# Order of the first loads and of the first modulated tiles: x tiles 0 and 1 before ctx tile 0

## What was changed

The first modulation unit and the first 256 KB of u's weights are loaded ahead of ctx. On TensorE, ScalarE and VectorE the order becomes: x tile 0, ctx's squares, x tile 1, ctx tile 0, ctx tile 1, and then tiles 2 to 7 as before. VectorE and ScalarE square ctx after the first modulation instead of ahead of it. `discretise` moves from behind modulation 1 to behind modulation 2, the first of the three steps of `state_powers` to between the norms and the modulation of tile 3, and the later S5 steps one tile later each. ScalarE's two Sin follow the row copy of unit 2 instead of unit 1. The columns of squares go to other PSUM places.

```diff
--- before.py
+++ after.py
@@ -61,7 +61,7 @@
 CTX_SQUARES = ((0, 4), (1, 2, 5, 6), (3, 7))
 ROW_BANKS = (4, 5)
 SPREAD_BANK = (7, 6)
-COLUMN_BANK = (2, 3)
+COLUMN_BANK = 3
 PRODUCT_BANK = {1: 4, 2: 5, 3: 6, 5: 7, 7: 3, 6: 0, 4: 1, 8: 2}
 
 
@@ -283,6 +283,14 @@
         LATE_UNITS = 16
         block = ctx.enter_context(nc.Block())
 
+        def by_use(k, v):
+
+            return 2 * (k + 1) - v if k > 1 else 3 + k - 2 * v
+
+        def square_column(v):
+
+            return (bank[SPREAD_BANK[0]][:, TOK:], bank[COLUMN_BANK][:, :])[v]
+
         def ring_ready(pe, u):
 
             pe.wait_ge(s_ring[u % RING], 16 * (u // RING + 1))
@@ -291,9 +299,9 @@
         @block.sync
         def _(sp):
             sp.dma_start(x_region[:, :], x_t).then_inc(s_x, 16)
-            sp.dma_start(ctx_region[:, :], ctx_t).then_inc(s_ctx, 16)
             sp.dma_start(early[0], early_w[0]).then_inc(s_early[0], 16)
             sp.dma_start(ring[:, U_INU, 0:512], ring_w[U_INU][:, 0:512]).then_inc(s_u0, 16)
+            sp.dma_start(ctx_region[:, :], ctx_t).then_inc(s_ctx, 16)
             sp.dma_start(early[1], early_w[1]).then_inc(s_early[1], 16)
             sp.dma_start(ring[:, U_INU, 512:UNIT], ring_w[U_INU][:, 512:UNIT]).then_inc(s_ring[U_INU], 16)
             sp.dma_start(early[2], early_w[2]).then_inc(s_early[2], 16)
@@ -417,7 +425,7 @@
             def square_columns(v):
 
                 for h in range(2):
-                    mx = pe.matmul(bank[COLUMN_BANK[v]][:, h:h + 1], square_part[v][:, h * P:(h + 1) * P], par("pick")[:, 0:1], start=True, stop=True)
+                    mx = pe.matmul(square_column(v)[:, h:h + 1], square_part[v][:, h * P:(h + 1) * P], par("pick")[:, 0:1], start=True, stop=True)
                 mx.then_inc(s_sq_used, 1)
 
             def spread(v):
@@ -428,15 +436,17 @@
                 pe.wait_ge(s_sqx[k % 2], k // 2 + 1)
                 mx = partial_squares(bank[6], k, TOK)
             mx.then_inc(s_part, 1)
-            for k in (1, 2, 0, 3, 5, 6, 4, 7):
-                by = next(e for e in range(3) if k in CTX_SQUARES[e])
-                pe.wait_ge(s_sqc[by], CTX_SQUARES[by].index(k) + 1)
-                mx = partial_squares(bank[7], k, 0)
-                if k == 3:
-                    pe.wait_ge(s_pk, 16)
-                    pe.wait_ge(s_partsb, 1)
-                    square_columns(1)
-            mx.then_inc(s_part, 1)
+            pe.wait_ge(s_pk, 16)
+            pe.wait_ge(s_partsb, 1)
+            square_columns(1)
+
+            def ctx_squares_summed():
+
+                for k in (1, 2, 0, 3, 5, 6, 4, 7):
+                    by = next(e for e in range(3) if k in CTX_SQUARES[e])
+                    pe.wait_ge(s_sqc[by], CTX_SQUARES[by].index(k) + 1)
+                    mx = partial_squares(bank[7], k, 0)
+                mx.then_inc(s_part, 1)
 
             pe.wait_ge(s_csilu, 1)
 
@@ -468,14 +478,13 @@
 
             def u_of_tile(k, v):
 
-                pe.wait_ge(s_h, 2 * (k + 1) - v)
+                pe.wait_ge(s_h, by_use(k, v))
                 for m in range(KS):
                     if k == 0 and v == 1 and m == 0:
                         pe.wait_ge(s_u0, 16)
                     elif k in (1, 4) and v == 1 and m == 0:
                         ring_ready(pe, U_INU + k // 4)
-                    elif k == 0 and v == 1 and m == COLUMN_BANK[0]:
-                        pe.wait_ge(s_std, 2)
+                    elif k == 1 and v == 1 and m == KS // 2:
                         pe.wait_ge(s_rdiag, 2)
                         spread(0)
                     cols = slice(v * TOK, (v + 1) * TOK)
@@ -488,20 +497,25 @@
             pe.wait_ge(s_rdiag, 1)
             spread(1)
             first_pick(0)
-            pe.wait_ge(s_partsb, 2)
-            square_columns(0)
             filler(0, 2)
             u_of_tile(0, 1)
             first_rows(1)
+            ctx_squares_summed()
+            first_pick(1)
+            pe.wait_ge(s_partsb, 2)
+            square_columns(0)
+            u_of_tile(1, 1)
+            first_rows(2)
             u_of_tile(0, 0)
-            first_pick(1)
-            first_rows(2)
-            u_of_tile(1, 1)
             first_pick(2)
+            u_of_tile(1, 0)
             first_rows(3)
-            u_of_tile(1, 0)
+            u_of_tile(2, 1)
             first_pick(3)
-            for k in range(2, KD):
+            first_rows(4)
+            u_of_tile(2, 0)
+            first_pick(4)
+            for k in range(3, KD):
                 u_of_tile(k, 1)
                 if k + 2 < KD:
                     first_rows(k + 2)
@@ -806,38 +820,40 @@
             act.wait_ge(s_cpad, 1)
             act.activation(c_silu.rearrange("p k v -> p v k"), pk_sb[:, 0:2 * KD].rearrange("p (v k) -> p v k", v=2),
                            ACT.Silu).then_inc(s_csilu, 1)
+            preload_sqrt()
+
+            def token_roots(v):
+
+                act.wait_ge(s_sq_used, 2 - v)
+                act.activation(rcol[:, 2 * v:2 * v + 2], square_column(v)[:, 0:2], ACT.Sqrt, scale=1.0 / D, bias=EPS).then_inc(s_std, 1)
+
+            def first_rows(k):
+                act.wait_ge(s_ada_ps, k + 1)
+                act.activation(rows1[:, k % 2, :], bank[ROW_BANKS[k % 2]][:, 0:2 * P], ACT.Copy).then_inc(s_rows, 1)
+
+            def modulated(k, v):
+
+                act.wait_ge(s_scale1, k + 1)
+                act.wait_ge(s_norm, by_use(k, v))
+                part = h_all[:, k, v * TOK:(v + 1) * TOK]
+                act.activation(part, part, ACT.Identity, scale=scale1[:, k, 1 - v:2 - v], bias=mod1[:, k, 0, 1 - v:2 - v]).then_inc(s_h, 1)
+
+            token_roots(1)
+            first_rows(0)
+            modulated(0, 1)
             act.wait_ge(s_ctx, 16)
             for k in CTX_SQUARES[0]:
                 act.activation(h_all[:, k, 0:TOK], ctx_sb[:, k, :], ACT.Square).then_inc(s_sqc[0], 1)
-
-            preload_sqrt()
-
-            def token_roots(v):
-
-                act.wait_ge(s_sq_used, 2 - v)
-                act.activation(rcol[:, 2 * v:2 * v + 2], bank[COLUMN_BANK[v]][:, 0:2], ACT.Sqrt, scale=1.0 / D, bias=EPS).then_inc(s_std, 1)
-
-            def first_rows(k):
-                act.wait_ge(s_ada_ps, k + 1)
-                act.activation(rows1[:, k % 2, :], bank[ROW_BANKS[k % 2]][:, 0:2 * P], ACT.Copy).then_inc(s_rows, 1)
-
-            def modulated(k, v):
-
-                act.wait_ge(s_scale1, k + 1)
-                act.wait_ge(s_norm, 2 * k + 2 - v)
-                part = h_all[:, k, v * TOK:(v + 1) * TOK]
-                act.activation(part, part, ACT.Identity, scale=scale1[:, k, 1 - v:2 - v], bias=mod1[:, k, 0, 1 - v:2 - v]).then_inc(s_h, 1)
-
-            token_roots(1)
-            first_rows(0)
-            modulated(0, 1)
+            first_rows(1)
+            modulated(1, 1)
             token_roots(0)
             modulated(0, 0)
-            first_rows(1)
+            modulated(1, 0)
+            first_rows(2)
             act.wait_ge(s_trig_in, 2)
             act.activation(small[:, 5 * DP:6 * DP], small[:, 4 * DP:5 * DP], ACT.Sin).then_inc(s_trig, 1)
             act.activation(small[:, 6 * DP:7 * DP], small[:, 4 * DP:5 * DP], ACT.Sin, scale=0.5).then_inc(s_trig, 1)
-            for k in range(1, KD):
+            for k in range(2, KD):
                 modulated(k, 1)
                 modulated(k, 0)
                 if k + 1 < KD:
@@ -1107,17 +1123,11 @@
             tt(phase, aim, dt, ALU.mult)
             settle()
             ts(turns, phase, 1.0 / TWO_PI, None, ALU.mult)
+            square_rows_copied(1)
             settle()
             ts(t0, turns, ROUND_MAGIC, ROUND_MAGIC, ALU.add, ALU.subtract)
-            dve.wait_ge(s_ctx, 16)
-            ctx_square(CTX_SQUARES[1][0])
-            ctx_square(CTX_SQUARES[1][1])
-            square_rows_copied(1)
-            ctx_square(CTX_SQUARES[1][2])
-            ctx_square(CTX_SQUARES[1][3])
             reduced(0)
             reduced(1)
-            square_rows_copied(0)
             dve.wait_ge(s_const, 2)
             reciprocal_diagonals(1)
             reduced(2)
@@ -1202,9 +1212,9 @@
                 tt(k_im, t3, turns, ALU.mult)
                 settle()
 
-            def state_powers():
-
-                for lo, n in ((1, 1), (2, 2), (4, 4)):
+            def state_powers(a, b):
+
+                for lo, n in ((1, 1), (2, 2), (4, 4))[a:b]:
                     def lead(r):
                         return power[:, r, lo, :].unsqueeze(1).broadcast_to([P, n, DP])
                     def rest_(r):
@@ -1235,22 +1245,34 @@
             dve.wait_ge(s_pk, 16)
             normed(0, 1)
             modulation(0)
+            dve.wait_ge(s_ctx, 16)
+            for k in CTX_SQUARES[1]:
+                ctx_square(k)
+            normed(1, 1)
+            square_rows_copied(0)
+            modulation(1)
             reciprocal_diagonals(0)
             normed(0, 0)
-            for k in range(1, KD):
+            normed(1, 0)
+            for k in range(2, KD):
```

(28 more changed lines are left out.)

## The computation

```python
def rms_norm(x, g):
    y = x32 * lax.rsqrt(jnp.mean(x32 * x32, axis=-1, keepdims=True) + EPS)
    return y.astype(x.dtype) * g

def modulate(x, g, shift, scale):
    return rms_norm(x, g) * (1 + scale) + shift

mod = c_silu @ w_ada + b_ada
sh1, sc1, ... = jnp.split(mod, 6)
h = modulate(x, g_mix, sh1, sc1)
hc = modulate(xc, g_mix, sh1c, sc1c)      # the same w_ada, with c_ctx
u_a  = (h  @ w_in)[..., :512]
u_ac =  hc @ w_in[:, :512]
# s5_discretize: exp, cos and sin of a * dt, then powers of it and
# bb = k * b, which become the matrices of the chunked scan
```

## Baseline

| what | value |
|---|---|
| time, median of 3 | 464.09 us |
| profiled execution: its own time, span of its trace | 465.78 us, 463.8 us |
| granted TensorE clock, mean | 0.995 |
| PE busy | 449.5 us (97%) |
| DVE busy | 406.5 us (88%) |
| ACT busy | 116.8 us (25%) |
| chain that ended last | PE 60%, DVE 31%, DMA 7%, issue 1%, ACT 1% |
| DVE busy in tenths, 40 slices of 11.6 us | 4599999999999867969836999999999999899974 |
| GB/s in the first four slices | 299 418 421 159 |

### One profiled run, no edit

One profiled execution on the slowest core, in us unless ns is written; L12 is line 12 of the kernel. 1 busy time (PEld: TensorE's weight loads), 2 busy tenths in 40 slices (PEclk: granted clock), 3 DMA queues, 4 the chain that ended last, 5 costly groups with the idle time before them and its releaser, 6 DMA issues.

```text
span 463.8 us, 7680 instructions
## 1 busy us (share of the span) xinstructions
PE 449.5 (97%) x2637; PEld 346.5 (75%) x2637; DVE 406.5 (88%) x817; ACT 116.8 (25%) x216; POOL 45.3 (10%) x73
## 2 busy tenths in 40 slices
PE   8999999989999997999999999999999999999995
PEld 5777857878888886885478888888888887444454
DVE  4599999999999867969836999999999999899974
ACT  5423355135104023201152222122122122200002
POOL 2001100002104222000000111011011011000000
PEclk9999999999999998999999999999999999999999
DMA  8994499743999999989069554564554354400002
GB/s 299 418 421 159 142 335 102 284 160 72 107 219 416 412 395 400 415 348 392 1 256 407 200 185 152 208 226 165 197 204 154 141 181 66 162 0 0 1 0 90
DMA packets 24604, 98.47 MB, mean 212 GB/s; under 512 B 7608, under 2 KB 9280, under 8 KB 16128
## 3 DMA queue, kind: packets, MB, share of 16 engines
q1 hardware_dynamic: 14592, 72.34, 44.5%
q0 software_dynamic: 5056, 18.61, 12.9%
q10 hardware_dynamic: 4928, 7.14, 4.2%
HBM read 95.49 MB, written 2.60 MB: 211 GB/s over the span
## 4 chain that ended last, share of the span: by engine, by line
PE 60%; DVE 31%; DMA 7%; issue 1%; ACT 1%; SPq 0%; DVEq 0%; ACTq 0%
PE bank L756 33%; DVE s_region L1052 13%; PE bank L767 12%; PE bank L667 5%; PE bank L711 5%; DVE z_region L1052 4%; DMA s_region<-mod_w 3%; DVE s_region L1171 2%; DMA s_region<-up_w 2%; PE bank L688 2%; DMA ctx_region<-ctx_t 2%; DVE merge_tmp L1052 1%; DVE s_region L1309 1%; DVE s_region L1421 1%; DVE h_all L1225 1%
## 5 line engine op out<-in xcount | busy, mean ns | idle before, releaser
L756 PE MATMUL bank<-h_all,s_region 128*128 128x256 f32 x704 | 152.3, 379 | 0.2 <-ACT h_all L966 0.2
L756 PEld LDWEIGHTS bank<-h_all,s_region 128*128 128x128 f32 x704 | 133.2, 190 | 19.1 <-ACT h_all L966 0.6
L1571 DVE SCALAR_TENSOR_TENSOR ctx_region<-ctx_region,pk_sb 128x189 f32<-128x189 f32 (+2 forms) x352 | 130.1, 441 | 0.3 <-DVE ctx_region L1571 0.2
L573 PE MATMUL bank<-h_all,ring_region 128*128 128x256 f32 x256 | 56.2, 380 | 0.1
L573 PEld LDWEIGHTS bank<-h_all,ring_region 128*128 128x128 f32 x256 | 48.4, 190 | 7.2 <-issue 0.4
L767 PE MATMUL bank<-s_region,ring_region 128*128 128x512 f32 (+1 forms) x132 | 47.9, 522 | 0.7 <-DMA s_region<-up_w 0.7
L767 PEld LDWEIGHTS bank<-s_region,ring_region 128*128 128x128 f32 x132 | 25.0, 190 | 23.2 <-issue 20.6
L984 ACT ACTIVATE ctx_region<-bank 128x512 f32<-128x512 f32 x22 | 13.1, 597 | 113.3 <-PE bank L756 60.1
L1052 DVE TENSOR_TENSOR s_region<-s_region,power 128x2048 f32<-128x2048 f32 (+1 forms) x16 | 38.1, 2419 | 0.2
L396 POOL TENSOR_TENSOR ring_region<-gates,ctx_region 128x256 f32 x22 | 17.3, 784 | 178.2 <-ACT gates L992 178.2
L482 PE MATMUL bank<-h_all,ring_region 128*128 128x256 f32 x128 | 31.1, 389 | 0.2 <-ACT h_all L829 0.2
(11 more groups left out here) (242 smaller groups left out, 538.1 us busy)
## 6 DMA issues: line engine op xcount, KB each, us to landing
s_region<-up_w SPq DMA_DIRECT2D x33, 1024.0 KB, 4.9
ring_region<-ring_w SPq DMA_DIRECT2D x20, 1024.0 KB, 9.3
s_region<-mod_w POOLq DMA_DIRECT2D x20, 512.0 KB, 15.3
s_region<-early_w SPq DMA_DIRECT2D x4, 1024.0 KB, 21.8
s_region<-out_w SPq DMA_DIRECT2D x4, 1024.0 KB, 13.0
gates<-mod_w ACTq DMA_DIRECT2D x8, 512.0 KB, 5.4
gates<-early_w SPq DMA_DIRECT2D x2, 1024.0 KB, 10.7
s_region<-k_scratch POOLq DMA_DIRECT2D x8, 256.0 KB, 12.0
```

Of the source, the lines that this page charges most:

```text
L573: mx = pe.matmul(bank[5 - j % 2][:, mm * TOK:(mm + 1) * TOK], ring[:, u % RING, (mm * KD + k) * P:(mm * KD + k + 1) * P], h_x[:, k, :], st ...
L756: mx = pe.matmul(bank[s % 3][:, half * TOK:(half + 1) * TOK], up_ring[:, s, (half * KD + k) * P:(half * KD + k + 1) * P], h2[:, k, :], sta ...
L1571: dve.scalar_tensor_tensor(out=o, in0=a, scalar=cw[:, tile[half], (dy + 1) * 3 + dx + 1], in1=o, op0=ALU.mult, op1=ALU.add).then_inc(s_con ...
```

## Expected

The prediction took load order until about 20 us, then VectorE, to bound the kernel. VectorE 2.7 us late, 0.2 us absorbed: 464.1 + 2.5 = 466.6 us, range 464.7 to 468.2.

## On the chip

Run time went up by 1.2%.

The changed kernel took 470.33 us (median of 5 runs, 468.15 to 471.86); the kernel before took 464.42 us (5 runs) beside it. The ratio is 1.0115 with a 95% interval of 1.008 to 1.015, so the change costs about 5.3 us. The ratio and its interval are worked out from all runs; the two medians alone are 5.9 us apart. The profiled execution took 471.86 us, the slowest of the five, with a span of 469.8 us, 6.0 us more than the span of before.

The account below looks back on a forecast made before the run.

Parts of the forecast that it names:

- a shift of VectorE's work at 20 to 50 us: VectorE, bounding the kernel from about 20 us on: its shift should reach the end nearly whole, the 14.82 us wait absorbing little.
- ctx's spread: End of ctx's chain of eight square sums, pick, root, reciprocal and spread, put at 20.5 us, ahead of ctx tiles 0 and 1.
- VectorE comes 2.7 us late: VectorE at the input matrices: discretisation expected at 24.5 us against a break-even start of 21.8 us.
- a start at 21.8 us: Break-even start of the discretisation on VectorE: 20.83 us before plus 1.0 us of tile 2's norms and modulation, now ahead.
- a start at 24.5 us: Expected start of the discretisation on VectorE, which needs the second Sin and modulation 2; it began at 20.83 us before.
- The row product of unit 1: Product for the second modulation unit, 1.07 us from 17.12 us before; unit lands near 15.1 us, product from about 15.2 us.
- The copy of unit 2's row: ScalarE's copy, after ctx's spread and ctx tiles 0 and 1, put at 22.5 us, with the Sin table behind it.
- the second Sin: On ScalarE behind unit 2's row copy and a 1.28 us Sin table, done at 24.6 us; the discretisation needs it.
- The 10.7 us that it calls a mean: Load time, called a mean, by which unit 1 was placed as landing near 15.1 us.
- the balance of 1.0 us: VectorE's norms and modulation of tile 2, 24.57 - 23.58, now ahead of the discretisation, setting break-even at 21.8 us.
- The 0.2 us that the prediction took off as absorbed: Part of VectorE's 2.7 us delay expected to be absorbed later, leaving 2.5 us at the end.
- The rival on the other side: ctx's chain closes by 17.5 us, discretisation at 20.2 us behind tile 2: 1.6 us gained, 462.5 us; chance of faster 0.10.

## Looking back

### Why the prediction was right on the side and wrong on the size

The main cause of the slower time: the S5 steps of VectorE were moved one tile later, behind picks that TensorE delivers late. The last of these picks, tile 7's, let VectorE go on at 49.04 us, and a pair of w products (4.49 us) that before had run ahead of it then still had to be done, so VectorE did everything after it 4.7 us later. With the S5 steps put back in their old slots, and ScalarE's two Sin moved ahead with them, the ratio to the kernel before was 1.0005 (0.9984 to 1.0026); with nothing but the S5 steps moved in the kernel before it was 1.0094 (1.0066 to 1.0122).

What held. The prediction said that a shift of VectorE's work at 20 to 50 us reaches the end nearly whole, and that the discretisation would come too late behind modulation 2, so that the change is slower. 4.5 us of VectorE work done twice in the kernel before made it 4.3 us slower, which shows the first point by itself. The way of counting held where VectorE sets the pace: with the old slots in the new order, the discretisation started at 21.86 us instead of 20.83 us, and VectorE was 1.0 us late from there on.

One of its placings held nearly to the number: ctx's spread was put at 20.5 us and ran at 20.62 us.

What failed is the size of the delay in the sum: "VectorE comes 2.7 us late" was 4.7 us. The sum took VectorE as the limit from the discretisation on: a start at 21.8 us would break even, so a start at 24.5 us would cost 2.7 us. It put the picks of the later tiles at nothing, without a reason. That step failed. In the changed kernel the chain of waits lies on TensorE from 19.65 to 49.0 us, and modulation 7 cannot start before TensorE's last pick, which began at 48.50 us. It ran at 49.04 us instead of 48.88 us, and behind it now stand a pair of w products and a w sum, 4.49 and 2.29 us, where before only the sum stood: 0.16 + 4.5 us make the 4.7 us.

The start of the discretisation was off as well, 25.71 us in place of 24.5 us, but this did not decide the time. With only the S5 steps moved in the kernel before, the discretisation did begin at 24.40 us, the chain of waits lay on TensorE from 24.86 us up to tile 7's pick, and VectorE was still 4.3 us late: the waits for the picks of tiles 4 and 7 were 0.31 and 1.27 us, where the changed kernel waited 0.36 us for tile 3's and 0.47 us for tile 7's. What was gained at the start was waited away at tile 7. Nearly the whole loss therefore arises with the old loads and the old order of x and ctx as well. Added up from the start instead, the same 4.7 us are 3.9 us (25.71 - 21.8) and the two waits of 0.4 and 0.5 us.

That placing missed because the prediction has no term for a tile's part of u on TensorE, 1.99 us. The row product of unit 1, put at 15.2 us, stood behind x tile 0's part and ran at 16.03 us. The copy of unit 2's row came at 23.15 us and not at 22.5 us, and the second Sin ended at 25.19 us and not at 24.6 us. Modulation 2, for which the sum has no time of its own, stood behind ctx tile 0's part and came last, at 25.38 us.

Three slips of the prediction's text changed little. Its start of 24.5 us lies 0.1 us before the end of the second Sin on which it rests. The 10.7 us that it calls a mean is the median of two loads. And the balance of 1.0 us holds behind tile 7, not at the input matrices, which stood one tile further back and began 5.2 us late (34.88 against 29.67 us).

These waits are the cost of fixed order. The operands of the second pair of w products were ready when the input matrices ended at 38.95 us, its scratch buffer was free when the first w sum ended at 47.78 us, and still it stood behind modulation 7 and that one's wait of 0.47 us. The Trainium skill, "TensorE: Matmul & The Clock Gate", section "Architectural detail", says that the queues of ScalarE and VectorE are strictly first in, first out; this trace agrees, as the pair started at 49.37 us, behind modulation 7. Which of the moved steps costs how much was not run one by one.

The 0.2 us that the prediction took off as absorbed did not show: the measured 5.3 us (3.7 to 7.0 us by the interval) are 0.6 us above VectorE's delay, which lies within the interval. In the profiled execution, the slowest of the five, TensorE's long stage was 6.9 us late and not 4.7: the request for the awaited modulation tile went out 4.8 us late, its wait was 1.2 us longer, and TensorE's matmuls behind it took 0.9 us longer at a lower granted clock. The Toeplitz loads were slower too: GpSimd waited 23.0 us for them behind their last issue instead of 20.8 us. Whether the change causes slower loads stays open: the same wait was 18.9 us with the S5 steps put back, 20.6 us with only the S5 steps moved, 21.5 us with only the order of loads put back and 19.7 us with the VectorE work done twice, one profile each, and does not follow the delay.

The rival on the other side, a discretisation at 20.2 us with tile 2 already done, did not come near: modulation 2 was at 25.38 us. What the change did win is small: x tile 0 was normed at 12.29 us instead of 13.32 us, and TensorE's last pick still came 0.6 us later than before, at 48.50 us.

### What to carry to other kernels

In an engine that is saturated later, a long step with ready operands belongs ahead of a short step that waits for another engine. Before a bulk step is moved behind a later handover, add up that other engine's work in program order up to the handover, each kind of instruction by its own row, and do it for the last handover too: what stands behind it cannot start earlier, however early the steps before it began. A long DMA wait in the chain is slack only if its request does not depend on the delayed engine. Adding a known amount of work to the engine and timing the kernel shows in one run whether a delay reaches the end, though not by which path.

### What the runs showed of the hardware

The windows of the changed kernel, 182 to 194 us: length, busy us of each engine with instructions, granted clock, DMA share, GB/s.

```profile
182.00:188.00 6.00, 2.40 (x6) 1.99 (x7) 3.27 (x9) 3.45 (x3) 0.53 (x1) 0.66 1.01 408
188.00:194.00 6.00, 6.00 (x23) 5.05 (x22) 5.42 (x11) 0.84 (x2) 1.57 (x3) 0.77 1.03 382
```

TensorE had been idle for 3.74 us, waiting for ScalarE's gelu of y, when it resumed at 185.60 us. The granted clock, 2.4 GHz at 1.00 and 1.2 GHz at half of it, was 0.66 and 0.77 in these windows, and 0.50 in each window of 2 us from 184 to 190 us. The 32 matmul records of that stage took 9.69 us. Before, after an idle time of 2.48 us, the clock was 0.80 and 0.92 in the windows 176 to 188 us, and they took 8.83 us; where TensorE came to them without idling, with the S5 steps put back or with 4.5 us of VectorE work done twice, they took 6.91 us. But the same idle time does not always cost this. The stage in two other kernels, first with only the order of loads put back, then with only the S5 steps moved in the kernel before:

```profile
186.35 7.14 PE L702 MATMUL bank<-u_x,ring_region 128*128 128x256 f32 x32 [2.88 <-ACT u_x L936]
183.46 7.14 PE L688 MATMUL bank<-u_x,ring_region 128*128 128x256 f32 x32 [2.19 <-ACT u_x L920]
```

There TensorE had idled 2.88 and 2.19 us, the granted clock stayed at 1.00, and the records took 7.14 us. So a wait of TensorE costs its own length here, and up to 2.8 us more (9.69 - 6.91) where the clock falls; the length of the wait alone does not tell whether it falls, as it did after 2.48 us and not after 2.88 us. The Trainium skill, "TensorE: Matmul & The Clock Gate", section "What's actually happening", gives 1.2 GHz for the idle and 2.4 GHz for the busy array; the windows at 0.50 and 1.00 agree.

Moving ctx's 1 MB behind 1.25 MB of weights in the same queue made it land about 4.3 us later (first use by GpSimd at 12.78 us instead of 8.46 us), where 1.25 MB at the 422 GB/s of the second slice would take about 3.1 us, an estimate from the page's row. The rest lies in a dip of the rate. GB/s in slices of 0.375 us from 0 to 15 us, first the kernel before, then the changed one:

```profile
GB/s 0 0 0 0 175 0 175 306 393 366 505 433 457 395 389 386 384 476 430 475 385 373 371 502 481 371 393 295 131 109 158 306 377 415 415 459 415 399 393 426
GB/s 0 0 0 0 175 44 328 131 488 388 433 366 351 395 427 520 407 386 384 365 329 193 131 98 142 273 448 524 371 393 415 503 437 371 393 459 524 339 399 426
```

Both fall to about 100 GB/s for some 2 us, from about 10.1 us before, when ctx had landed at 8.4 us, and from about 7.9 us now, ahead of ctx. What the dip lacks against some 410 GB/s is about 0.5 MB, or 1.2 us, an estimate from these slices. What causes the dip was not tried.
